# Last chunk of a down projection as plain matmuls by token halves, with the final norm of the first half beside the second

### What does this kernel compute?

```python
def rmsnorm(x, g):
    y = x * rsqrt(mean(x * x, axis=-1, keepdims=True) + EPS)
    return y * g

def swiglu(h, w_gate, w_up, w_down):
    return (silu(h @ w_gate) * (h @ w_up)) @ w_down

# x: (4, 2048, 2048) float32, D_MODEL = 2048, D_FF = 5632
x = x + swiglu(rmsnorm(x, norm2_g), w_gate, w_up, w_down)
return rmsnorm(x, final_g)
```

### What was edited?

The last chunk's down projection (8 hidden blocks by 16 output blocks) leaves Winograd's form. It is eight plain matmuls for each output block and token half, all 16 blocks of the first half and then all of the second, in six rotating banks. The five first blocks start with the six hidden blocks that are ready. The four weight loads of the stage stay resident for both halves; the fourth lies where the weight sums were. No sums of weights or activations are made for this chunk. Each result is added to `x1v` by VectorE, squared by ScalarE and summed by GpSimd; the last square goes to the ones matmul directly. After two blocks of the second half, the first half's row factor is made and written to PSUM bank 6, with a copy in SBUF for GpSimd, and its blocks are scaled and stored between those of the second half. The second half's factor and its scaling follow at the end. Stores are of one block and one half.

```diff
--- before.py
+++ after.py
@@ -45,7 +45,7 @@
     for c in range(NCH):
         if c + 1 < NCH:
             units.append(("ff", c + 1, 0))
-        units += [("dn", c, u) for u in range(8 // dn_groups(c))]
+        units += [("dn" if c + 1 < NCH else "dl", c, u) for u in range(8 // dn_groups(c))]
         if c + 1 < NCH:
             units += [("ff", c + 1, f) for f in range(1, CHUNKS[c + 1])]
     return units
@@ -109,6 +109,10 @@
         elif kind == "ff":
             fi = F0[key[1]] + key[2]
             blk = quad(w_gate, fi, w_up, fi)
+        elif kind == "dl":
+            rows = [(F0[key[1]] + f) * 128 for f in range(8)]
+            blk = np.concatenate([w_down[r:r + 128, b * 128:(b + 1) * 128] for b in range(4 * key[2], 4 * key[2] + 4)
+                                  for r in rows], axis=1)
         else:
             _, c, u = key
             ng, n2 = dn_groups(c), CHUNKS[c] // 2
@@ -274,7 +278,8 @@
         s_h, s_p, s_c = dsem(), dsem(), dsem()
         s_x = [dsem() for _ in range(8)]
         s_x1 = [dsem() for _ in range(16)]
-        s_o = [dsem() for _ in range(NB)]
+        s_o = [dsem() for _ in range(2 * NB)]
+        s_dl = dsem()
         s_slot = [dsem() for _ in range(3)]
         s_ex = [dsem() for _ in range(2)]
         block = es.enter_context(nc.Block())
@@ -362,7 +367,8 @@
         r_xg = [res("xg%d" % b) for b in range(NB)]
         r_S = [res("S%d" % h) for h in range(2)]
         r_SF = [res("SF%d" % h) for h in range(2)]
-        r_out = [res("out%d" % b) for b in range(NB)]
+        r_out = [res("out%d" % b) for b in range(2 * NB)]
+        r_dl = res("dl")
         r_act = [{k: res("act%d%s" % (i, k)) for k in HB} for i in range(5)]
         for d_ in r_act:
             for k_, a_ in ALIAS.items():
@@ -447,7 +453,7 @@
             sqc = {"n": 0}
 
             def prep(n):
-                if n >= len(UNITS) or UNITS[n][0] == "ff" and UNITS[n][1] == 0 and UNITS[n][2] < NPL:
+                if n >= len(UNITS) or UNITS[n][0] == "dl" or UNITS[n][0] == "ff" and UNITS[n][1] == 0 and UNITS[n][2] < NPL:
                     return
                 if n == 16:
                     ring["list"] = PCS
@@ -1027,16 +1033,14 @@
                         d, bank(Y), tD[par], ALU.mult, [r_bank[Y], r_tD[par]], [r]))
                     urg[6].append(lambda par=par, d=actv(slot, o2), r=ra[o2]: tt(
                         d, tE[par], tS[par], ALU.mult, [r_tE[par], r_tS[par]], [r]))
-                    urg[6].append(lambda slot=slot, odd=odd: act_sums(slot, odd))
+                    if c != last_c:
+                        urg[6].append(lambda slot=slot, odd=odd: act_sums(slot, odd))
                     carry = run_group(prods, urg, carry)
                     issue()
                     continue
+                if u[0] == "dl":
+                    break
                 ng, n2 = dn_groups(c), CHUNKS[c] // 2
-                last = c == last_c
-                if last and u[2] == 0:
-                    for go in carry:
-                        go()
-                    carry = []
                 slots = [slot_of(pair0[c] + k) for k in range(n2)]
                 for g in range(ng):
                     j = u[2] * ng + g
@@ -1044,24 +1048,90 @@
                     prods = products(n, g * n2, n2, bk, lambda bn, k: actv(slots[k], bn),
                                      lambda bn: [r_act[s][bn] for s in slots])
                     urg = residual(par, bk, j)
-                    if last:
-                        stat_hooks(urg, j, SF, r_SF, j == 0, ["dve", "pool", "pool", "pool"], False, j == 7)
                     carry = run_group(prods, urg, carry, left=ng - 1 - g)
                 issue()
+
+
+            ND = len(UNITS) - 4
+            off, sz = JOFF[UNITS[ND + 3]]
+            em.hand(r_dl, [r_pc[o] for o in PCS])
+            em.op("pool", lambda e: e.dma_start(out=ba(PCS[0], sz), in_=wpack[:, off:off + sz]), writes=[r_dl],
+                  sem=s_dl, inc=16)
+            slots = [slot_of(pair0[last_c] + k) for k in range(4)]
+
+            def dlw(b):
+                u = b // 4
+                kb, rr = (RAW[(ND + u) % 3], list(rawq(ND + u).values())) if u < 3 else (PCS[0], [r_dl])
+                return ba(kb, 4096).rearrange("p (b f d) -> p b f d", b=4, f=8)[:, b % 4], rr
+
+            def dl_mm(h, b, B, f0, f1):
+                w, rr = dlw(b)
+
+                def f(e):
+                    ins = None
+                    for k in range(f0, f1):
+                        op = ("1" if k % 2 == 0 else "2") + str(h + 1)
+                        ins = e.matmul(bank(B), w[:, k, :], actv(slots[k // 2], op), start=(k == 0), stop=(k == 7),
+                                       skip_group_check=True)
+                    return ins
+                rd = [r_act[slots[k // 2]][("1" if k % 2 == 0 else "2") + str(h + 1)] for k in range(f0, f1)]
+                em.op("pe", f, rr + rd, [r_bank[B]])
+
+            def dl_post(h, b, B):
+                addx(h, b, bank(B), [r_bank[B]])()
+                if b == 0:
+                    func(SF[:, h, :], x1v[:, h, b, :], AF.Square, [r_x1[h][b]], [r_SF[h]])
+                    return
+                i = sqc["n"] % 2
+                sqc["n"] += 1
+                func(tE[i], x1v[:, h, b, :], AF.Square, [r_x1[h][b]], [r_tE[i]])
+                if b < NB - 1:
+                    tt(SF[:, h, :], SF[:, h, :], tE[i], ALU.add, [r_SF[h], r_tE[i]], [r_SF[h]], "pool")
+                return i
+
+            def fin_rstd(h, i):
+                ones_mm(bank(6 + h), SF[:, h, :], True, False, [r_SF[h]], [r_bank[6 + h]])
+                ones_mm(bank(6 + h), tE[i], False, True, [r_tE[i]], [r_bank[6 + h]])
+                func(SF[:, h, :], bank(6 + h), AF.Sqrt, [r_bank[6 + h]], [r_SF[h]], scale=1.0 / D, bias=EPS)
+                dve(lambda e: e.reciprocal(out=bank(6 + h), in_=SF[:, h, :]), [r_SF[h]], [r_bank[6 + h]])
+                acopy(SF[:, h, :], bank(6 + h), [r_bank[6 + h]], [r_SF[h]])
+
+            def final(h, b, eng):
+                v, rr = x1v[:, h, b, :], [r_x1[h][b]]
+                if eng == "pool":
+                    func(v, v, AF.Copy, rr + [R["prm"]], rr, scale=PW(GF + b))
+                    tt(v, v, SF[:, h, :], ALU.mult, rr + [r_SF[h]], rr, "pool")
+                else:
+                    stt(v, v, PW(GF + b), bank(6 + h), ALU.mult, ALU.mult, rr + [r_bank[6 + h], R["prm"]], rr)
+                o = h * NB + b
+                spdma(out_v[:, h, b, :], v, rr, [r_out[o]], s_o[o])
+
+            own = [3 * par, 3 * par + 1, 3 * par + 2]
+            oth = [3 - 3 * par + q for q in range(3)]
+            rot = oth + [6, 7] + [(own + oth)[q % 6] for q in range(2 * NB - 5)]
+            for b in range(5):
+                dl_mm(0, b, rot[b], 0, 6)
             for go in carry:
                 go()
-
-
-            stats(SF, r_SF, None)
+            pend = None
+            lasti = None
             for b in range(NB):
-                rr = [r_x1[0][b], r_x1[1][b]]
-                if b % 4 == 3:
-                    func(x1v[:, :, b, :], x1v[:, :, b, :], AF.Copy, rr + [R["prm"]], rr, scale=PW(GF + b))
-                    tt(x1v[:, :, b, :], x1v[:, :, b, :], SF[:, :, :], ALU.mult, rr + r_SF, rr, "pool")
-                else:
-                    stt(x1v[:, :, b, :], x1v[:, :, b, :], PW(GF + b), SF[:, :, :], ALU.mult, ALU.mult,
-                        rr + r_SF + [R["prm"]], rr)
-                spdma(out_v[:, :, b, :], x1v[:, :, b, :], rr, [r_out[b]], s_o[b])
+                B = rot[b]
+                dl_mm(0, b, B, 6 if b < 5 else 0, 8)
+                lasti = dl_post(0, b, B)
+            for b in range(NB):
+                B = rot[NB + b]
+                dl_mm(1, b, B, 0, 8)
+                if b == 1:
+                    fin_rstd(0, lasti)
+                i1 = dl_post(1, b, B)
+                if b >= 2:
+                    final(0, b - 2, "pool" if b % 4 == 1 else "dve")
+            final(0, NB - 2, "dve")
+            fin_rstd(1, i1)
+            final(0, NB - 1, "pool")
+            for b in range(NB):
+                final(1, b, "pool" if b % 3 == 2 else "dve")
             em.wait_tokens("sp", [t for r_ in r_out for t in r_.w])
 
         @block.sync
```

### What does the profiler show before the change?

How to read it: one execution, slowest core, us unless ns; L and a number is a source line. 1 busy time by engine, 2 the same in 40 slices (tenths; PEclk the granted TensorE clock), 3 DMA queues, 4 the chain that set the end, 5 groups by cost and what they waited for, 6 DMA issues and landing times.

```text
span 1667.6 us, 20967 instructions; the slowest of 8 cores (1663.0 to 1667.6 us)
## 1 busy us (share of the span) xinstructions
PE 1497.4 (90%) x6681; PEld 643.0 (39%) x6812; DVE 1200.4 (72%) x1817; ACT 287.9 (17%) x467; POOL 318.8 (19%) x309
## 2 busy tenths in 40 slices
PE   8677999999999999977889999999999999999770
PEld 3122444444444444412334434443443444344320
DVE  1346777886667778666887697678768867977877
ACT  2210111121212123311111101110110111011231
POOL 0110000000000016711130041014003200410472
PEclk8599999999999999999999999999999999999995
DMA  9104444434445468412435445444444445444305
GB/s 246 37 0 76 76 77 77 92 63 88 84 83 91 75 167 195 79 24 51 76 54 99 76 76 94 84 79 83 93 80 84 91 76 97 79 78 85 67 1 201
DMA packets 25913, 143.12 MB, mean 86 GB/s; under 512 B 2768, under 2 KB 3024, under 8 KB 11216
## 3 DMA queue, kind: packets, MB, share of 16 engines
q0 software_dynamic: 17568, 116.40, 38.5%
q1 hardware_dynamic: 8240, 25.37, 4.7%
HBM read 249.77 MB, written 8.39 MB: 155 GB/s over the span
## 4 chain that ended last, share of the span: by engine, by line
PE 80%; DVE 10%; issue 8%; ACT 1%; POOL 1%; DVEq 0%; ACTq 0%; POOLq 0%
PE ps L402 69%; DVE arena L383 6%; PE ps L623 6%; PE ps L552 3%; DVE arena L389 3%; POOL arena L383 1%; PE ps L531 1%; ACT arena L393 0%; PE ps L609 0%; DVE arena L561 0%; ACT arena L386 0%; DVEq L189 0%; DVEq L245 0%; ACTq L245 0%; DVE cnt_sb L684 0%
## 5 line engine op out<-in xcount | busy, mean ns | idle before, releaser
L402 PE MATMUL ps<-arena 128*128 128x512 bf16 x5908 | 1324.1, 381 | 73.4 <-DVE arena L383 46.4
L402 PEld LDWEIGHTS ps<-arena 128*128 128x128 bf16 x6032 | 584.0, 98 | 808.9 <-issue 133.3
L383 DVE TENSOR_TENSOR arena<-ps,arena 128x512 f32<-128x512 f32 (+1 forms) x722 | 484.3, 687 | 250.4 <-PE ps L402 198.8
L383 DVE TENSOR_TENSOR arena<-arena 128x1024 bf16<-128x1024 bf16 (+6 forms) x797 | 537.1, 711 | 25.7 <-ACT arena L393 11.2
L383 POOL TENSOR_TENSOR arena<-arena 128x512 f32<-128x512 f32 (+2 forms) x183 | 253.0, 1395 | 289.6 <-DVE arena L383 188.4
L422 POOL DMA_DIRECT2D arena<-wpack x106 | 57.7, 544 | 860.6 <-PE ps L402 538.1
L386 ACT COPY arena<-ps 128x512 f32<-128x512 f32 (+1 forms) x154 | 85.9, 564 | 480.7 <-PE ps L402 428.2
L623 PE MATMUL ps<-arena 128*128 128x512 bf16 x250 | 98.7, 402 | 45.3 <-DVE arena L389 8.9
L393 ACT ACTIVATE arena<-arena 128x512 f32<-128x512 f32 (+1 forms) x141 | 87.2, 627 | 300.1 <-DVE arena L383 244.2
L383 DVE TENSOR_TENSOR arena<-arena,ps 128x512 f32<-128x512 f32 x128 | 87.6, 685 | 70.8 <-PE ps L402 70.5
L389 DVE SCALAR_TENSOR_TENSOR arena<-arena,prm 128x512 bf16<-128x512 f32 (+1 forms) x76 | 87.9, 1213 | 9.7 <-ACT arena L393 8.7
(11 more groups left out here) (19 smaller groups left out, 53.2 us busy)
## 6 DMA issues: line engine op xcount, KB each, us to landing
arena<-wpack POOLq DMA_DIRECT2D x106, 1024.0 KB, 7.9
arena<-x_t SPq DMA_DIRECT2D x8, 1024.0 KB, 23.3
arena<-x_t SPq DMA_DIRECT2D x16, 512.0 KB, 14.5
out<-arena SPq DMA_DIRECT2D x16, 512.0 KB, 6.1
arena<-wpack POOLq DMA_DIRECT2D x16, 320.0 KB, 5.4
arena<-x_t SPq DMA_DIRECT2D x1, 128.0 KB, 2.4
prm<-sparams SPq DMA_DIRECT2D x1, 64.0 KB, 3.0
pos_sb<-pos SPq DMA_DIRECT2D x1, 8.0 KB, 21.3
```

Of the source, the lines that this page charges most:

```text
L383: em.op(eng, lambda e: e.tensor_tensor(out=out, in0=a, in1=b, op=op), reads, writes)
L402: ins = e.matmul(out, lhs(k), rhs(k), start=(start and k == 0), stop=(k == n - 1), skip_group_check=True)
```

### What were the times without the change?

| | |
|---|---|
| time, median of 3 | 1669.61 us (1667.53 to 1745.33) |
| time of the profiled execution | 1669.14 us |
| its span, slowest core (all cores) | 1667.6 us (1663.0 to 1667.6) |
| TensorE busy | 1497.4 us, 90% of the span |
| VectorE busy | 1200.4 us, 72% |
| ScalarE, GpSimd busy | 287.9 us, 318.8 us |
| the chain that ended last | PE 80%, DVE 10%, issue 8% |

### What happened to the run time?

The edit saved 1.7% of the run time.

The changed kernel takes 1641.32 us (median; the kernel before beside it 1669.53): a ratio of 0.983, with a 95% interval of 0.9812 to 0.9848. That is 28.2 us or 1.7% less. The span of the profiled execution is 1639.2 us on the slowest core, and 1634.1 to 1637.2 on the other seven. One execution of each kernel fell in a slower state (1745.33 and 1889.04 us), and the ratio leaves these out. Up to about 1411 us the traces keep step within 0.1 us; by 1467 us, still ahead of the stage, the changed kernel is 1.1 us ahead.

A forecast was written before the change was run, and what follows sets the result against it. GpSimd's second-half sums, not the products, were to set the end: 1615 us, plus 8.5 for the factor and 2 for the first block, 14 of stores, 2.5 run-out: 1642 span, 1643 us with 1.5 between span and time; range 1633 to 1653.

The forecast's parts named there:

- The added products cost less than the waits that go: Last stage on TensorE: the change adds 32 products but takes the waits away, including 2.21 us at the start.
- the case named for the other side: Dense stage loses the full clock for 260 products: 56 us more, about 1700 us; slower had a chance of 0.02.
- The products do not set the end; GpSimd's sums of the second half do: Second half: products end near 1610 us, but GpSimd's sums and scalings, starting about 1592.5, end near 1615.
- the 17 operations: GpSimd in the second half: first sum, 13 more sums and three scalings, at 1.3 us each.
- Sums over channels, root, reciprocal and copy in 8.5 us: After GpSimd's sums: two ones sums, root, reciprocal (3.3 us) and copy take about 8.5 us.
- Seventeen stores at 316 GB/s are 14 us: At the end, from 1625.5 us: seventeen stores, 4.46 MB, take 14 us, with a run-out of about 2.5 more.
- The rate of before: Final stores: 316 GB/s, taken from the profile before the change, prices 4.46 MB at 14 us.
- Some 8 us come from the stage before: Part of the gain ahead of the final stores: some 8 us, beside half of the stores being hidden.

### Why was the prediction right?

It forecast 1643 us, and 1641.3 was measured. The 28.2 us have two main causes. First, the new stage keeps TensorE busy without a break, where it had been idle for 15.9 us while VectorE and ScalarE made sums, squares and copies. Second, the order by token halves lets half of the output be stored under the products of the other half. With the plain form alone (the norm's squares summed by GpSimd beside it), and the rest of the norm and all stores behind it as before, the kernel took 1652.7 us (17.3 us less than before, 1670.0); with the first half scaled early too, but its stores held back, 1652.4; with the stores let go, 1641.3. So, taken in this order, the two parts are some 17 and 11 us; early stores beside Winograd's form were not tried.

What had made TensorE idle is shown less well. In the chunk ahead, the same 224 products in Winograd's form, without the norm's squares beside them, took 54.9 us with 5.1 idle; in the last stage they took 68.3. So the traces put most of the idle time down to Winograd's sums and the norm's squares meeting on the same engines, and not to the form by itself. No run separates the two. By these rows, an estimate: without a norm beside them, 256 plain products (55.6 us) would have won nothing over the 54.9.

Point by point:

- *The added products cost less than the waits that go.* Right. All 256 ran in 55.6 us without idle time, at 0.217 us each; the clock granted to TensorE stayed at its full level of 2.4 GHz (1.00 from 1550 to 1582 us on all eight cores), so the case named for the other side, a stage at half the clock with some 1700 us, did not come. The forecast put the end of the products at 1610 us and they ended at 1606.9. Of the difference, 1.3 us are the earlier start of the stage (1549.3 for 1550.6). The rest is the first half's two sums over channels, priced at 1.9 us each from rows whose granted clock was 0.50 to 0.59; here they took 1.02 and 1.10.
- *The products do not set the end; GpSimd's sums of the second half do.* Right, and the step that the rest hangs on. VectorE is held by the first half's reciprocal until 1588.3 us (1591 was forecast), the squares reach GpSimd at 1589.8 (1592.5), and the 17 operations end at 1613.5 (1615). They took 1.39 us each, 1.27 of work and the rest between them, against 1.3 in the sum; the earlier start more than made up for the slower pace. With GpSimd's sums of the second half left out, the kernel took 1633.3 us, 8.0 less.
- *Sums over channels, root, reciprocal and copy in 8.5 us.* They took 9.25, from 1613.59 to 1622.84. TensorE had waited 6.73 us, and its clock was granted at 0.50, 1.2 GHz: the two sums took 4.24 us, twice the 2.1 of the first half.
- *Seventeen stores at 316 GB/s are 14 us.* The mechanism is right, the term was too large: from 1626 to 1636 the DMA engines moved 378 GB/s with a share of 1.03, and the 4.46 MB were through in 12.8 us (1625.7 to 1638.6), run-out included, against 16.5 in the sum (14 and 2.5 for the run-out). The rate of before was an average over a window that held its run-out already (42 GB/s in its last 2 us), so the sum counted a run-out twice. This is the largest error of the sum, 3.7 us. The terms ahead of it were off too, but nearly cancel, which is luck: GpSimd's sums ended 1.4 us earlier, the chain behind them took 0.75 longer, and from its copy to the first stored bytes it was 2.9 us for 2, so the stores began at 1625.7 us for 1625.5. The Trainium skill, DMA: Bandwidth & Descriptors, Specifications, gives some 358 GB/s of HBM for a core; by that figure the stores would take an estimated 12.5 us. The window measured here lies 6% above it, and the measurement decides.
- *Some 8 us come from the stage before.* This was a net figure, and read as a share of the stage it is too small. The ones matmuls of the second half did start 9.3 us earlier than any did before (1622.86 to 1613.59). But with the plain form alone they start at 1606.14. So making and using the first half's factor amid the second half hands 7.5 us back: its two sums put off the last product by 2.2 us, and GpSimd ends 6.6 us behind that product instead of 1.3. GpSimd starts late, as the reciprocal stalls the adds and so the squares, and it has three scalings among its sums; no run tells these two apart.

The row factor in a PSUM bank is the smallest part: with it in SBUF the kernel took 1644.1 us, 2.8 more. Beside GpSimd, VectorE's scaling took 1.16 us amid the stage and 1.74 to 1.85 behind it when both of its tensors lay in SBUF; it took 0.74 behind GpSimd's last operation, or when one input was the bank. The Trainium skill, SBUF — State Buffer, Who interferes with whom, says that a VectorE instruction with two SBUF inputs contends with a GpSimd instruction that reads SBUF, and that one with at most one, outside the modes that use two ports, does not; the runs agree, with 1.74 to 1.85 us and 0.74.

What would still be won by a better place for the first half's reciprocal, or by taking the three scalings off GpSimd, was not tried.

### What carries over to other kernels?

A scheme that saves products pays only while the engines that make its sums keep up. Here it kept up in the chunk ahead (54.9 us for 224 products) and not in the last stage, which also carries the norm's squares and sums (68.3 us); there an eighth fewer products were worth less than an unbroken stream (55.6 us for 256). Order that stage so that part of the output is finished early: the stores under the products were worth their own time at the full DMA rate (4.19 MB in 11.0 us). Then look at the slow chain behind the last product (here GpSimd's sums): what holds it up was paid in full (leaving the sums out gave back 8.0 us), and the engine that waited for it came back at half its clock.

### What was not expected of the hardware?

- The two float32 matmuls of a sum over channels took 1.02 us right behind the products, and 2.06 to 2.12 after TensorE had idled for 6.7 us (granted clock 0.50): a wait was paid a second time.
- With one 2 KB run for each partition, stores of 256 KB moved 354 to 398 GB/s in the full windows of the changed kernel; in the run with all stores at the end, the mean from 1630 to 1640 us was 359.
- With the factor in SBUF, VectorE and GpSimd slowed each other, but by less than if each had waited for the other's whole instruction: five scalings on VectorE (1.74 to 1.85 us each) beside five operations on GpSimd (1.26 to 1.71) were done in 8.5 us. At the pace of the changed kernel (11 scalings in 7.33 us, 6 operations in 7.42) five of each would take 9.5 us one behind the other.
